# A decoder block on eight cores: VectorE's order changed, a weight ring of five slots, constant matmuls at the start

**Trace summary.** The page is one execution under the profiler, slowest core; times in us unless marked ns, Lnnn a source line. Parts: engine busy times, 40 slices in busy tenths (PEclk is TensorE's granted clock), DMA queues, the critical chain, the costliest instruction groups (busy, mean ns, idle before and its releaser), DMA issues.

```text
span 3119.2 us, 47734 instructions; the slowest of 8 cores (3094.9 to 3119.2 us)
## 1 busy us (share of the span) xinstructions
PE 2951.4 (95%) x14736; PEld 1418.5 (45%) x15024; DVE 1924.9 (62%) x3990; ACT 1153.0 (37%) x1742; POOL 429.1 (14%) x451
## 2 busy tenths in 40 slices
PE   7899998999999999999999999999999999999995
PEld 3444444444444444444444444444444445444442
DVE  4557565575665666656675665766657665566744
ACT  2424244342443424434244342434434244342322
POOL 1112121020200102011020110202011020110201
PEclk9999999999999999999999999999999999999997
DMA  9998889776563635546354463634536354364531
GB/s 187 190 173 216 182 200 240 191 205 190 184 221 135 231 136 176 177 149 230 133 188 169 142 224 136 227 132 163 202 145 231 136 180 174 140 227 142 185 123 67
DMA packets 82759, 552.15 MB, mean 177 GB/s; under 512 B 9426, under 2 KB 9426, under 8 KB 22100
## 3 DMA queue, kind: packets, MB, share of 16 engines
q1 hardware_dynamic: 65524, 439.46, 40.2%
q0 software_dynamic: 16992, 109.62, 17.3%
HBM read 566.38 MB, written 58.72 MB: 200 GB/s over the span
## 4 chain that ended last, share of the span: by engine, by line
PE 69%; DVE 14%; issue 7%; DMA 6%; POOL 1%; ACT 1%; DVEq 0%; SPq 0%; ACTq 0%; POOLq 0%
PE bank L362 28%; PE bank L352 13%; PE bank L459 7%; PE bank L387 7%; PE bank L446 6%; DMA wsc<-ring 2%; DVE sv L773 2%; DMA ring<-wall 2%; PE bank L468 2%; DVE Xr L712 1%; DVE Fp L730 1%; DMA ring<-wsc 1%; DVE Fp L731 1%; POOL st_sv L1016 1%; DVE qxT L746 1%
## 5 line engine op out<-in xcount | busy, mean ns | idle before, releaser
L352 PE MATMUL bank<-ring,hT 128*128 128x512 bf16 x3504 | 786.3, 381 | 22.2 <-DMA ring<-wsc 9.0
L362 PE MATMUL bank<-hT,ring 128*128 128x512 bf16 x3488 | 776.3, 379 | 7.6 <-DMA ring<-wall 1.7
L352 PEld LDWEIGHTS bank<-ring,hT 128*128 128x128 bf16 x3584 | 350.1, 98 | 439.5 <-issue 29.6
L362 PEld LDWEIGHTS bank<-hT,ring 128*128 128x128 bf16 x3584 | 347.8, 98 | 411.1 <-issue 2.4
L557 ACT ACTIVATE SQ<-Xr 128x512 bf16<-128x512 f32 x256 | 161.2, 630 | 602.2 <-DVE Xr L892 520.0
L1011 POOL TENSOR_TENSOR Xr<-Xr,F 128x512 f32<-128x512 f32 x128 | 165.4, 1296 | 869.3 <-DVE F L719 869.2
L459 PE MATMUL bank<-hT,ring 128*128 128x512 bf16 x992 | 243.1, 381 | 6.9 <-DVE hT L706 4.8
L362 PE MATMUL bank<-gu,ring 128*128 128x512 bf16 x992 | 236.0, 380 | 7.8 <-DMA ring<-wall 3.8
L362 PE MATMUL bank<-retT,ring 128*128 128x512 bf16 x1008 | 233.9, 380 | 0.8
L387 PE MATMUL bank<-hT,ring 128*128 128x512 bf16 x1008 | 227.7, 382 | 6.7 <-DVE hT L698 5.9
L446 PE MATMUL bank<-mergedT,ring 128*128 128x512 bf16 x1008 | 225.3, 379 | 5.7 <-DVE mergedT L885 4.9
(11 more groups left out here) (88 smaller groups left out, 3424.9 us busy)
## 6 DMA issues: line engine op xcount, KB each, us to landing
ring<-wsc SPq DMA_DIRECT2D x316, 1024.0 KB, 5.9
ring<-wall POOLq DMA_DIRECT2D x68, 1024.0 KB, 13.4
Fp<-xt SPq DMA_DIRECT2D x64, 512.0 KB, 5.7
Xr<-xt SPq DMA_DIRECT2D x32, 1024.0 KB, 14.2
out<-Xr POOLq DMA_DIRECT2D x32, 1024.0 KB, 9.3
wsc<-ring SPq DMA_DIRECT2D x24, 1024.0 KB, 10.6
cs<-cstab SPq DMA_DIRECT2D x16, 896.0 KB, 6.2
pT<-pt POOLq DMA_DIRECT2D x16, 256.0 KB, 7.7
```

The costliest lines, as they stand in the source:

```text
L352: ins = h.matmul(o, lhsT=hv[:, kt, chunk(c)], rhs=w[:, kt, :], start=(kt == 0), stop=(kt == 7))
L362: ins = h.matmul(o, lhsT=w[:, kt, chunk(m)], rhs=src[:, kt, :], start=(kt == 0), stop=(kt == 7))
```

**Starting point.**

| what | value |
|---|---|
| time, median of 3 | 3118.28 us (3116.28 to 3122.9) |
| the profiled execution | 3120.77 us; span of the slowest core 3119.2 us |
| spans of the eight cores | 3094.9 to 3119.2 us |
| granted TensorE clock, mean by core | 0.982 to 0.986 |
| busy: PE / PEld / DVE / ACT / POOL | 95% / 45% / 62% / 37% / 14% of the span |
| chain that ended last | PE 69%, DVE 14%, issue 7%, DMA 6% |
| DMA share, 80 to 150 us and 150 to 300 us | 0.97 and 0.92 |
| DMA share, 300 to 700 us and 1900 to 2300 us | 0.84 and 0.50 |

**Task.**

```python
h = rms_norm(x, g_mixer)
q, k, v, ret_gate, su, sv, sgu_gate, merge_ret, merge_sgu = split(h @ w_in)   # widths 512, 512, then 7 x 1024
# A: retention, 4 heads, chunks of 128 positions, a state carried from chunk to chunk
ret = retention(rotary(q), rotary(k), v)
ret = unit_norm(ret per head) * silu(ret_gate)
# B: spatial gating, within chunks of 128 positions
v_n = unit_norm(gelu(sv))
mixed = tril(ws[g]) @ v_n + bs[g]
sgu = gelu(su) * mixed * silu(sgu_gate)
merged = sigmoid(merge_ret) * (ret @ w_ret_out) + sigmoid(merge_sgu) * (sgu @ w_sgu_out)
x = x + merged @ w_out
x = x + sigmoid(rms_norm(x, g_ple) @ w_ple_gate) * (p @ w_ple_proj)
return rms_norm(x, g_final)      # x: 16 x 4096 x 1024, float32
```

**Patch.** On VectorE `out_piece` and `q_xi` stand behind `mix`, the output pieces alternating with the next stage's squares; `sv_norm` is cut in two, so that the statistics of a chunk are issued before the normalisation of the chunk before; in the retention the statistics of a chunk stand before its state update; the constants of the mixing are made after stage 0's rotary part. The ring has five slots; the negated sine table and the widened decay table `ZF` are given up for its space, with a scalar of -1.0 in the product and a broadcast in their place. TensorE runs 24 constant matmuls before the first mean square and 12 after it. GpSimd stores the output later in the stage and takes the roots of `sv` before it waits for `sv`'s block; SyncE loads `Xr` after the blocks of `v` and `rg`; the last stage's output is stored in eight pieces on two queues.

```diff
-NRING = 4
+NRING = 5
-C_DT, C_XI, C_ZF, C_END = 0, 512, 1024, 1536
+C_DT, C_XI, C_ZF, C_END = 0, 512, 1024, 1028
-T_K, T_COS, T_SIN, T_END = 0, 768, 1280, 1792
+T_K, T_COS, T_SIN, T_END = 0, 512, 1024, 1536
...
             h.wait_ge(const_pool, 3)
+            for _ in range(24):
+                h.matmul(bank[7][:], lhsT=ones[:], rhs=brow[:], start=True, stop=True)
             mean_square("a", 0)
+            for _ in range(12):
+                h.matmul(bank[7][:], lhsT=ones[:], rhs=brow[:], start=True, stop=True)
...
-                h.tensor_tensor(out=tbv[:, :, 0, :], in0=xv[:, :, 1, :], in1=nsin, op=ALU.mult)
+                h.scalar_tensor_tensor(out=tbv[:, :, 0, :], in0=xv[:, :, 1, :], scalar=-1.0, in1=psin, op0=ALU.mult, op1=ALU.mult)
...
-            def sv_norm(s, c):
+            def sv_aggr_(s, c):
                 i = 4 * s + c
                 h.wait_ge(sv_stats, 8 * s + c + 5)
                 h.bn_aggr(out=st_sv[:, c, 0:2], in_=sv12[:, c, :].rearrange("p (a b) -> p a b", a=2, b=6)).then_inc(sv_aggr, 1)
                 h.wait_ge(sv_aggr, i + 1)
                 h.tensor_scalar(out=st_sv[:, c, 2:3], in0=st_sv[:, c, 1:2], scalar1=GN_EPS, scalar2=None, op0=ALU.add).then_inc(sv_eps, 1)
+
+            def sv_norm(s, c):
+                i = 4 * s + c
                 h.wait_ge(sv_rstd, i + 1)
...
# ret_a(s, c): bn_stats, bn_aggr and the add of GN_EPS now ahead of the four state32 updates and the copy to state_bf
...
                 k_add(s, NCH - 1)
-                if s > 0:
-                    root("f", s - 1)
-                    for m in range(8):
-                        out_piece(s - 1, m)
+                if s == 0:
+                    mixing_constants()
                 for c in range(NCH):
                     sv_st(s, c, 0)
-                for hd in range(4):
-                    q_xi(s, hd)
                 for c in range(NCH):
                     sv_st(s, c, 1)
-                    sv_norm(s, c)
+                    sv_aggr_(s, c)
+                    if c >= 1:
+                        sv_norm(s, c - 1)
+                sv_norm(s, NCH - 1)
                 for dt in range(8):
                     sg(s, dt)
                 for dt in range(8):
                     mix(s, dt)
+                if s > 0:
+                    root("f", s - 1)
+                for m in range(8):
+                    if s > 0:
+                        out_piece(s - 1, m)
+                    if nxt and m >= 1:
+                        add_square("a", s + 1, m)
+                for hd in range(4):
+                    q_xi(s, hd)
                 if nxt:
-                    for m in range(1, 8):
-                        add_square("a", s + 1, m)
                     root("a", s + 1)
...
# GpSimd
-                if s > 0:
-                    for hf in range(2):
-                        store(s - 1, hf)
-                behind(s, B_SV)
                 for c in range(NCH):
                     sv_root(s, c)
+                behind(s, B_SV)
                 behind(s, B_SV + 1)
...
-                for b in range(B_SG, B_MR0):
+                for b in range(B_SG, B_V + 1):
+                    behind(s, b)
+                if s > 0:
+                    for hf in range(2):
+                        store(s - 1, hf)
+                for b in range(B_V + 1, B_MR0):
                     behind(s, b)
...
-            for hf in range(2):
-                store(s, hf)
+            for m in range(0, 8, 2):
+                h.wait_ge(xo_done, 8 * s + m + 1)
+                h.dma_start(out=out_d[s, :, m, :], in_=Xr[:, m, :]).then_inc(last_even[m // 2], 16)
...
# SyncE
+                for b in range(B_V, B_MR0):
+                    turn(s, b)
                 for hf in range(2):
                     load_xr(s, hf)
-                for b in range(B_V, B_PG):
+                for b in range(B_MR0, B_PG):
                     turn(s, b)
+            for m in range(1, 8, 2):
+                h.wait_ge(xo_done, 8 * (nst - 1) + m + 1)
+                h.dma_start(out=out_d[nst - 1, :, m, :], in_=Xr[:, m, :]).then_inc(last_odd[m // 2], 16)
```

More of the change, by code:

```diff
@@ L250, in build_program @@
         xr_out = sems("xr_out", 2)
+        last_even, last_odd = sems("last_even", 4), sems("last_odd", 4)
         p_in = sems("p_in", 2)
@@ L633, in _ @@
                         evict(("sv", s, c, hf), Fp[:, c, half(hf)], AF.Gelu)
+                if s == 0:
+                    h.wait_ge(const_dve, 6)
                 for dt in range(8):
@@ L751, in k_mul @@
                 k, _ = U[("k", s, c)]
-                t4 = CS[:, T_K:T_COS].rearrange("p (t c f) -> p t c f", t=3, c=4, f=64)
+                t4 = CS[:, T_K:T_COS].rearrange("p (t c f) -> p t c f", t=2, c=4, f=64)
                 tav = Fp[:, c, 0:512].rearrange("p (h t f) -> p h t f", h=4, t=2, f=64)
@@ L755, in k_mul @@
                 cosb = t4[:, 0, c, :].unsqueeze(1).unsqueeze(1).to_broadcast([128, 4, 2, 64])
-                nsin = t4[:, 2, c, :].unsqueeze(1).to_broadcast([128, 4, 64])
                 psin = t4[:, 1, c, :].unsqueeze(1).to_broadcast([128, 4, 64])
@@ L809, in ret_a @@
                 par = c % 2
+                src = [bank[kr[hd // 2]][:, (hd % 2) * 256:(hd % 2 + 1) * 256] for hd in range(4)]
+                h.wait_ge(*full("rr", s, c, 1))
+                for hd in range(4):
+                    ins = h.bn_stats(out=rt24[:, par, hd * 6:(hd + 1) * 6], in_=src[hd])
+                ins.then_inc(rt_stats, 1)
+                h.wait_ge(rt_stats, i + 1)
+                for hd in range(4):
+                    ins = h.bn_aggr(out=st_mv[:, c, 2 * hd:2 * hd + 2], in_=rt24[:, par, hd * 6:(hd + 1) * 6].unsqueeze(1))
+                ins.then_inc(rt_aggr, 1)
+                mv2 = st_mv[:, c].rearrange("p (h t) -> p h t", h=4, t=2)
+                h.wait_ge(rt_aggr, i + 1)
+                h.tensor_scalar(out=st_rs[:, c, 0:4], in0=mv2[:, :, 1], scalar1=GN_EPS, scalar2=None, op0=ALU.add).then_inc(ret_eps, 1)
                 if s % 8 == 0 and c == 0:
@@ L822, in ret_a @@
                 h.tensor_copy(out=state_bf[:], in_=state32[:]).then_inc(state_done, 1)
-                src = [bank[kr[hd // 2]][:, (hd % 2) * 256:(hd % 2 + 1) * 256] for hd in range(4)]
-                for hd in range(4):
[L825 to L833, removed]
                 h.wait_ge(*evac("rg", s, c, 0))
@@ L892, in x1_piece, with mixing_constants @@
                 h.tensor_tensor(out=Xr[:, m, :], in0=bank[k][:], in1=Xr[:, m, :], op=ALU.add).then_inc(bank_evac[k], 1)
+            def mixing_constants():
+                h.wait_ge(ws_in, 16)
+                h.tensor_tensor(out=v3(wsT[:], 4, 128), in0=v3(wsp[:, W_WST:W_END], 4, 128),
+                                in1=wsp[:, W_MASK:W_WST].unsqueeze(1).to_broadcast([128, 4, 128]), op=ALU.mult).then_inc(const_dve, 1)
+                h.wait_ge(bs_in, 16)
+                h.tensor_copy(out=hi2, in_=bs2).then_inc(const_dve, 1)
+                h.wait_ge(const_dve, 2)
+                h.tensor_copy(out=hi2f, in_=hi2).then_inc(const_dve, 1)
+                h.wait_ge(const_dve, 3)
+                h.tensor_tensor(out=lo2f, in0=bs2, in1=hi2f, op=ALU.subtract).then_inc(const_dve, 1)
+                h.wait_ge(const_dve, 4)
+                h.wait_ge(const_pool, 3)
+                h.tensor_copy(out=brow[0:2, :], in_=lo2f).then_inc(const_dve, 1)
+                h.wait_ge(const_dve, 5)
+                h.tensor_copy(out=brow[0:1, :], in_=hi2[0:1, :]).then_inc(const_dve, 1)
             h.wait_ge(gpk_in, 16)
@@ L899, in _ @@
                 h_piece(0, m)
[L900 to L913, removed]
             for s in range(nst):
@@ L1054, in _ @@
                     h.wait_ge(k_roped, 4 * s + c + 1)
-                    h.tensor_tensor(out=kz[:, c, :], in0=hp_k(c), in1=ZFm, op=ALU.mult).then_inc(kz_done, 1)
-                if s > 0:
-                    for hf in range(2):
-                        store(s - 1, hf)
-                behind(s, B_SV)
+                    h.tensor_tensor(out=v3(kz[:, c, :], 4, 128), in0=v3(hp_k(c), 4, 128), in1=ZFm.unsqueeze(2).to_broadcast([128, 4, 128]),
+                                    op=ALU.mult).then_inc(kz_done, 1)
                 for c in range(NCH):
                     sv_root(s, c)
+                behind(s, B_SV)
                 behind(s, B_SV + 1)
@@ L1081, in _ @@
                 x2_piece(s, m)
-            for hf in range(2):
-                store(s, hf)
-            for hf in range(2):
-                h.wait_ge(xr_out[hf], 16 * nst)
+            for m in range(0, 8, 2):
+                h.wait_ge(xo_done, 8 * s + m + 1)
+                h.dma_start(out=out_d[s, :, m, :], in_=Xr[:, m, :]).then_inc(last_even[m // 2], 16)
+            for j in range(4):
+                h.wait_ge(last_even[j], 16)
         @block.sync
@@ L1147, in _ @@
                 turn(s, B_SG + 1)
+                for b in range(B_V, B_MR0):
+                    turn(s, b)
                 for hf in range(2):
                     load_xr(s, hf)
```

(15 more changed lines are left out.)

**Outcome.** The kernel now needs 1.3% less time.

The changed kernel took 3077.92 and 3081.27 us, against 3116.28 to 3125.02 us before: a ratio of 0.9869 with a 95% interval of 0.984 to 0.9897, about 41 us faster. Two more of its runs had one die at a lower granted clock; such runs are left out of every ratio here. The profiled execution took 3077.92 us, with cores of 3064.0 to 3076.4 us and a granted clock of 0.987 to 0.990.

What follows compares the result with a forecast made beforehand. TensorE, busy 95% of the span, was taken as the bound, so only shortening its waits pays. Gains of 66, 10, 8, about 4, 2 and 4 us sum to 94 us, giving 3024 us, between 2998 and 3058 us.

Steps and rivals of the forecast that it cites:

- The direction: Whole kernel: faster by over 0.2% at 0.95, within 0.2% at 0.03, slower at 0.02.
- the main wait: Before the position-mixing matmuls: TensorE's largest wait, 56.7 us in 26 waits on ScalarE's evictions of the gate groups.
- The wait in front of the mixing, 5.5 us a stage: Transposes to value projection: 5.5 us gained a stage in the twelve stages after the copy phase, 66 us.
- The loss of 6.2 us: Mid-span stretch: value projection started at 1638.99 but could have near 1632.5, so about 6.2 us were lost.
- The moved output pieces and scaled queries: VectorE, behind the mixing products: some 8 us earlier for the gate groups; moved work fits the value projection's 17.2 us.
- Statistics ahead of the state update: In the retention: taking statistics before the state update gives 4 us.
- The first stages, 10 us: First four stages, DMA engines 84 to 97% busy: only 10 us gained there together.
- the fifth slot, 8 us: Weight ring: removes part of the waits for weights, largest group 9.0 us; 8 us with slower wide-weight loads.
- The constant matmuls, 2 us: TensorE's constant matmuls: a gain of 2 us.
- The split last store, 4 us: Last store: splitting it gives about 4 us.
- The cross-check of 183 us a stage: Late window: 1954 matmuls per 400 us are 921 in 188.5 us a stage, which would become 183 us.
- The way to a slower time: Clock granted 0.95 instead of 0.98, or moved pieces delay next stage's squares: gain eaten, near 3130 us; slower overall 0.02.

**Why the prediction was wrong.**

The forecast was 3024 us (2998 to 3058), a gain of 94 us; 3078 to 3081 us were measured, a gain of 41 us. The direction and the main wait were right. What failed are two terms of the sum that were booked as gains and were losses: the statistics moved ahead of the state update, and the first stages with the fifth ring slot. **The main cause of the measured gain is that VectorE reaches the gate products earlier, so that TensorE no longer stands in front of the position mixing: from the last transpose of k to the value projection it takes 3.35 us for 8.3 to 8.9 us in nearly every stage, 92 us less over the 16 stages of the slowest core. The main cause of its being less than half of the forecast is that the statistics put ahead of the state update, and scratch copies queued behind the Xr loads, gave about 50 us back: with the state update first again and the Xr loads moved behind the merge-gate blocks the kernel took 3028.9 us (median), 0.9705 of before.**

The copy phase below is stages 0 to 4, in which the weights still come as float32 and are copied to scratch; a late stage is one after it.

- **The wait in front of the mixing, 5.5 us a stage: right in kind and nearly in size.** About 5.2 us of this stretch went in a usual stage, and 12.8 us in stage 0 (16.1 to 3.35 us), where the constants of the mixing had also held VectorE. The loss of 6.2 us that the forecast read from one stage is 6.5 us by its own numbers (1638.99 - 1632.5), and that stage had the longest idle time of the later ones, 4.18 us for a usual 2.8. A late stage nevertheless fell only from 188.5 to 185.1 us, 37.4 us over eleven periods where 66 us were forecast for twelve stages, because the retention took 1.65 us of each back. The clock had little part: in the stage read, the granted clock between 1629 and 1640 us was 0.84 after 4.18 us of idle TensorE and the mixing took 5.80 us; in the next, at a granted clock of 1.00, it took 5.52 us, and in the changed kernel 3.51 us. ScalarE's evictions, which give the banks back, set that pace. The Trainium skill, in "TensorE: Matmul & The Clock Gate", Part 1, gives the idle engine 1.2 GHz and the busy one 2.4 GHz; the trace agrees, with mixing groups of 0.85 and 0.43 us.
- **Which part of the order does it: wrong in its share.** The moved output pieces and scaled queries, 8 us of VectorE's time, were named as what makes VectorE earlier. With them back in their old place the stretch was only 5.0 to 5.5 us: 3.4 us stayed won and the move is worth about 1.8 us of it. The 3.4 us go with the overlapped normalisation: VectorE's waits for GpSimd's root fell from 3.66 to 0.51 us in the stages compared. Without the move the kernel took about 3110 us, 0.9991 of before.
- **Statistics ahead of the state update, "4 us gained": wrong in sign.** The forecast gives no reason for the term. What the new order saves is VectorE's own wait for GpSimd's root, 1.28 us a time in the late stages of the kernel before, for which TensorE stood only 5.2 us in the whole kernel. What TensorE did need from VectorE there was the bank of the state product, taken by the second merge-gate group: it waited 24.4 us for it, in 44 waits. With the state update first again these waits were gone, a late stage fell from 185.1 to 183.5 us, and the time to 3051 to 3056 us.
- **The first stages, 10 us, and the fifth slot, 8 us: wrong in sign in the copy phase.** Up to the value projection of stage 4 the slowest core gained 4.8 us in all (883.3 to 878.5 us): 12.1 us in stage 0, and then a loss of 7.3 us, as stages 0 to 4 took 792.3 us for 785.0 us. The forecast read the DMA share as a limit that would swallow part of the gain, and did not follow the waits between queues. The Xr loads wait for the output store, which the change issues later; in SyncE's queue they stand ahead of the scratch copies of the merge-gate blocks; GpSimd waits for such a copy (29.59 us) before it takes the retention's root; VectorE waits for the root (20.81 us), TensorE for VectorE (18.44 us). In three stages this made 33.8 us. With the Xr loads behind those blocks 6.3 us were left, stages 0 to 4 took 764.6 us, and the profiled execution 3051.57 us.
- **The fifth slot taken by itself: no gain, by the cores a loss.** With four slots in the changed kernel the waits for weights rose from 18.5 to 29.4 us, but the wait at the retention's transposes fell from 33.8 to 4.0 us. Six cores of the profiled execution, all but two whose granted clock fell to 0.81, took at most 3066.6 us, and another run 3071.9 us, against 3076.4 us for the slowest core with five slots and run times of 3078 and 3081 us. So by two runs of each the slot cost about 10 us, which the interval of the ratio (0.9821 to 0.9961, for 0.9869 with five slots) does not yet separate. Why the two waits trade was not isolated, and whether the slot pays once the Xr loads are moved was not run.
- **The constant matmuls, 2 us: nothing was gained.** Without them the kernel took 3073.2 to 3074.6 us. With them the first projections ran faster and ended in waits for weights of up to 2.4 us.
- **The split last store, 4 us: mis-sized.** From stage 15's value projection to the end it took 162.0 us before and 161.5 us in the changed kernel; with the state update first, which also shortens the retention of that stage, 159.8 us. No run isolates it.
- **The cross-check of 183 us a stage** took the same 5.5 us off the measured 188.5 us and so checked nothing. It was the kernel without its new costs: 185.1 us as changed, 183.5 us with the state update first.
- **The way to a slower time** did not come: the granted clock was 0.987 to 0.990 and not 0.95, above the 0.982 to 0.986 of before, and the moved pieces did not delay the next stage's squares: in the late stages TensorE never waited for them.

**What to carry to other kernels.**

Where work of an engine is reordered, ask for each moved piece not how long that engine waits but which buffer or bank comes free later, and who claims it next: 2 us of statistics ahead of a bank's release cost TensorE 0.55 us a time, and 24 us over the kernel. Where a queue holds a transfer that waits for another engine, everything behind it waits too; follow in the phase with the most traffic what stands behind each blocking load. A gain that is read off one stretch is a gain of the period only after the other stretches of the period have been read in the new order.

**What the runs showed of the hardware.**

Copies and stores took much longer in the crowded phase than their medians suggest. From issue to landing the median of a scratch copy was 10.6 us before and 13.8 us in the changed kernel, and that of an output store 9.3 and 10.3 us; yet the output store issued at 492.51 us was waited for until about 522 us, and the copies behind it until 548 us.

A lower clock in a stretch need not be what lengthens it. After 4.18 us of idle time the mixing ran its first groups at the 1.2 GHz level and took 5.80 us; with the clock at its full level in the next stage it took 5.52 us, as the banks came no faster. Where they were free in time it took 3.51 us.

The granted clock can fall on two cores of a die alone: with four slots cores 2 and 3 had 0.81 between 150 and 200 us while cores 0 and 1 had 0.93 and 1.00.
